# Out-projection taken row tile by row tile, with one buffer record per tile of h

## The chip, the cores and the metric

The kernel runs on one Trainium2 chip, as one program on 8 cores. Each core works on its own part of the batch; the cores exchange nothing. The metric is the device time of the slowest core in microseconds (us). TensorE is PE in the profile (PEld its weight loads), VectorE is DVE, ScalarE is ACT, GpSimd is POOL, SyncE is SP.

## The reference

One layer of a streaming encoder, for 4 prompts of 2048 frames and 8 short samples of 32 frames, model width 2048:

```
h = layer_norm(x, ln_in_g, ln_in_b)
mixed = concat([attention(h), rwkv7(h)]) @ w_out          # 2048 -> 2048
h = layer_norm(ALPHA * h + mixed, ln1_g, ln1_b)           # LN1
f = (gelu(g) * u) @ w_down,  [g ; u] = causal_dwconv3(h @ w_up)
h = layer_norm(ALPHA * h + f, ln2_g, ln2_b)
```

Attention is a sliding window over 64-frame chunks, rwkv7 a delta-rule state scan. The change is in the second and third lines: the out-projection, the residual and LN1.

## The kernel before

Each core runs the sequence of one prompt (2048 frames) in four groups of 512 frames, `for gi in range(ngroups)`; group 3 also holds the 32 sample frames. A group goes through its stages one after the other: input norm to `hT` (feature-major, bf16), attention and rwkv into `mixT` (feature-major, bf16), then out-projection and LN1, then the FFN. Group 0 stops ahead of the out-projection. Group 1 needs LN1 only for its last row tile of 128 frames (the FFN's convolution looks back two frames). Groups 2 and 3 do all: four row tiles in group 2, five in group 3, the fifth of 32 rows.

The order of work is written out by hand. Every `op(engine, fn, r=..., w=...)` appends to that engine's stream, so an engine runs its operations in the order of the code. `Sched._needs` puts waits ahead of an operation: for the last writer of each buffer that it reads, and for the last writer and all readers of each that it writes. A `Buf` is the unit of this, whatever part of the tile is touched. One `op` on TensorE is a whole group of matmuls. A buffer of a new scope inherits, in `grave`, the last uses of all buffers of closed scopes, and its first write waits for them. `bank()` hands out the eight PSUM banks in turn.

Weights are loaded by `Prefetch`, which issues on POOL's queue, converting float32 to bf16, and keeps as many loads ahead as it has slots; a load into a used slot waits for the matmuls that read it.

Out-projection and LN1 before: `Z` holds all row tiles in float32. The outer loop goes over the four blocks of 512 output columns, with two slots `wos` of 2 MB for `w_out`; the inner loop goes over the row tiles. A block matmul is 16 matmuls of 512 columns and four of 128 columns that add ALPHA times the residual from `hT`; ScalarE or VectorE copies its bank to `Z`. After all blocks, tile by tile: `ln_stats` (four statistics on VectorE, one square root on ScalarE and small operations), one ScalarE pass that normalises the tile to bf16 (`xnb`), and `to_feature_major`: 16 transposes on TensorE into four banks, and 16 scale-and-shift copies into `h1T`, four by ScalarE, four by VectorE, and again. `h1T` is `hT` under another name: the result overwrites the input.

The FFN then opens a scope with its own slots for `w_dn` (two loads of 2 MB on POOL's queue) and streams `w_up` through the three slots `wsl` behind them on the same queue. In group 2 its first matmuls need `h1halo`, copied from group 1's tile.

Of the kernel before, what the change touches and what calls it, by code (L numbers as in the profile page):

```python
# [7 lines left out]
BF16 = mybir.dt.bfloat16  # L8
AF = mybir.ActivationFunctionType
# [6 lines left out]
D = 2048  # L16
NT = 2048
GT = 512
# [208 lines left out]
def build(debug=None, ngroups=NG, stop=None):  # L227
# [5 lines left out]
    scope_bufs = [[]]  # L233
# [9 lines left out]
    def sb(name, shape, dt=F32):  # L243
        uid[0] += 1
        name = "%s_u%d" % (name, uid[0])
        h = stack[-1].enter_context(nc.sbuf_tensor(name, list(shape), dt))
        b = Buf(name, grave)
        scope_bufs[-1].append(b)
        return T(h, b)
# [16 lines left out]
    def op(eng, fn, r=(), w=()):  # L266
        S.op(eng, fn, [t.b for t in r], [t.b for t in w])
# [23 lines left out]
    w_outd = din("w_out", [4, 128, 16, 512])  # L291
# [190 lines left out]
    for gi in range(ngroups):  # L482
# [5 lines left out]
        with scope():  # L488
# [640 lines left out]
            with scope():  # L1129
# [7 lines left out]
                        n += 1  # L1137
                ntl = n
                with scope():
                    Z = sb("Z", [128, ntl, D])  # L1140
                    wos = Prefetch(Slots("wos", [128, 16, 512], 2), [w_outd[b_] for b_ in range(4)])
                    for blk in range(4):
                        wt = wos.next()
                        for (sg, ti, rows, idx) in post_tiles:
                            c0 = sg.off + ti * 128
                            pb = bank()

                            def mm(e, pb=pb, wt=wt, c0=c0, rows=rows, blk=blk):
                                r_ = None
                                for kc in range(16):  # L1150
                                    e.matmul(pb[:rows, 0:512], mixT[:, kc, c0:c0 + rows], wt[:, kc, :], start=(kc == 0), stop=False)
                                for j in range(4):
                                    r_ = e.matmul(pb[:rows, j * 128:(j + 1) * 128], hT[:, blk * 4 + j, c0:c0 + rows], aidentb, start=False, stop=(j == 3))
                                return r_
                            op("pe", mm, r=[mixT, hT, wt, cb], w=[pb])
                            if (idx + blk) % 2 == 0:
                                op("act", lambda e, pb=pb, idx=idx, rows=rows, blk=blk: e.copy(Z[:rows, idx, blk * 512:(blk + 1) * 512], pb[:rows, 0:512]), r=[pb], w=[Z])
                            else:
                                op("dve", lambda e, pb=pb, idx=idx, rows=rows, blk=blk: e.tensor_copy(Z[:rows, idx, blk * 512:(blk + 1) * 512], pb[:rows, 0:512]), r=[pb], w=[Z])
                    xnbs = [sb("xnb1_0", [128, D], BF16), sb("xnb1_1", [128, D], BF16)]  # L1160
                    for k_, (sg, ti, rows, idx) in enumerate(post_tiles):
                        zt = T(Z.h[:, idx, :], Z.b)
                        mv = ln_stats(zt, rows, "l1")
                        xnb = xnbs[k_ % 2]
                        op("act", lambda e, zt=zt, xnb=xnb, mv=mv, rows=rows: e.activation(
                            xnb[:rows, :], zt[:rows, :], AF.Identity, bias=mv[:rows, 3:4], scale=mv[:rows, 2:3]), r=[Z, mv], w=[xnb])
                        to_feature_major(xnb, rows, h1T, sg.off + ti * 128, V_L1G, V_L1B)
                dump("h1T%d" % gi, h1T, h1T[:], [128, 16, TG])
                if gi == 1:
                    op("dve", lambda e: e.tensor_copy(h1halo[:], h1T[:, :, GT - 2:GT]), r=[h1T], w=[h1halo])  # L1170
                    continue
                if stop == "ln1":
                    continue
                with scope():
# [15 lines left out]
                    def emit_up(pi):  # L1190
                        aT = actT[pi % 2]
                        for j in range(4):
                            for gvx in range(2):
# [14 lines left out]
                                for sg in segs:  # L1208
                                    T_ = sg.T
                                    pb = bank()  # L1210

                                    def mm(e, pb=pb, wt=wt, sg=sg, T_=T_):
                                        r_ = None
                                        for kc in range(16):
                                            r_ = e.matmul(pb[:, 0:T_], wt[:, kc, :], h1T[:, kc, sg.off:sg.off + T_], start=(kc == 0), stop=(kc == 15))
                                        return r_
                                    op("pe", mm, r=[wt, h1T], w=[pb])
                                    uo = sg.uoff
                                    cs = slice(sg.off, sg.off + T_)
                                    op("act", lambda e, pb=pb, uo=uo, T_=T_, U=U: e.copy(U[:, uo + 2:uo + 2 + T_], pb[:, 0:T_]), r=[pb], w=[U])  # L1220
                                    op("dve", lambda e, uo=uo, U=U, sg=sg, ft=ft: e.tensor_copy(U[:, uo:uo + 2], sg.cvc[:, ft, :]), r=[sg.cvc], w=[U])
                                    op("dve", lambda e, uo=uo, U=U, sg=sg, ft=ft, T_=T_: e.tensor_copy(sg.cvc[:, ft, :], U[:, uo + T_:uo + T_ + 2]), r=[U], w=[sg.cvc])
                                    op("act", lambda e, uo=uo, U=U, T_=T_, acc=acc, cs=cs, ft=ft: e.activation(
                                        acc[:, cs], U[:, uo + 2:uo + 2 + T_], AF.Identity, bias=cvb[:, ft:ft + 1], scale=cvw[:, ft, 2:3]), r=[U, cvb, cvw], w=[acc])
                                    op("dve", lambda e, uo=uo, U=U, T_=T_, acc=acc, cs=cs, ft=ft: e.scalar_tensor_tensor(
                                        acc[:, cs], U[:, uo + 1:uo + 1 + T_], cvw[:, ft, 1:2], acc[:, cs], ALU.mult, ALU.add), r=[U, cvw, acc], w=[acc])
                                    op("dve", lambda e, uo=uo, U=U, T_=T_, acc=acc, cs=cs, ft=ft: e.scalar_tensor_tensor(
                                        acc[:, cs], U[:, uo:uo + T_], cvw[:, ft, 0:1], acc[:, cs], ALU.mult, ALU.add), r=[U, cvw, acc], w=[acc])
                                    if gvx == 0:
                                        op("act", lambda e, acc=acc, cs=cs: e.activation(acc[:, cs], acc[:, cs], AF.Gelu), r=[acc], w=[acc])  # L1230
                                    else:
                                        op("dve", lambda e, cs=cs, aT=aT, j=j: e.tensor_tensor(aT[:, j, cs], accs[(j % 2) * 2][:, cs], accs[(j % 2) * 2 + 1][:, cs], ALU.mult),
                                           r=[accs[(j % 2) * 2], accs[(j % 2) * 2 + 1]], w=[aT])

                    def emit_down(pi):
                        aT = actT[pi % 2]
                        wd = wds.next()
                        for (sg, ti, rows, idx) in post_tiles:
                            c0 = sg.off + ti * 128
                            for cb4 in range(4):  # L1240
                                pb = bank()

                                def mmd(e, pb=pb, wd=wd, c0=c0, rows=rows, cb4=cb4, aT=aT, pi=pi):
# [5 lines left out]
                                        for j in range(4):  # L1249
                                            r_ = e.matmul(pb[:rows, j * 128:(j + 1) * 128], h1T[:, cb4 * 4 + j, c0:c0 + rows], aidentb, start=False, stop=(j == 3))  # L1250
                                    return r_
                                op("pe", mmd, r=[aT, wd, h1T, cb], w=[pb])
                                if pi == 0:
                                    op("act", lambda e, pb=pb, idx=idx, rows=rows, cb4=cb4: e.copy(R[:rows, idx, cb4 * 512:(cb4 + 1) * 512], pb[:rows, 0:512]), r=[pb], w=[R])
                                else:
# [252 lines left out]
```

How the kernel before makes its waits and increments, by code:

```python
    def _needs(self, eng, reads, writes):  # L90
        need = {}
        wd = self.waited[eng]
        def add(kc):
            k, c = kc
            if k[0] == "E" and k[1] == "pe" and eng == "pe":
                return
            if wd.get(k, 0) >= c:
                return
            if need.get(k, 0) < c:
                need[k] = c
        for b in reads:
            if b.w is not None:
                add(b.w)
        for b in writes:
            if b.w is not None:
                add(b.w)
            for k, c in b.r.items():
                add((k, c))
        st = self.streams[eng]
        for k, c in need.items():
            wd[k] = c
            sem = self.sems[k]
            st.append(lambda e, sem=sem, c=c: e.wait_ge(sem, c))
# [9 lines left out]
    def op(self, eng, fn, reads=(), writes=()):  # L124
# [3 lines left out]
        c = self.count[key]  # L128
        sem = self.sems[key]
        rec = _Rec()
        fn(rec)
        calls = rec.calls
        self.streams[eng].append(lambda e, calls=calls, sem=sem: _replay(e, calls).then_inc(sem, 1))
        self.ninst[eng] += 1
        self._mark(key, c, reads, writes)
# [14 lines left out]
    def finish(self):  # L150
        fin = {}
        for k, c in self.final:
            fin[k] = max(fin.get(k, 0), c)
        for k, c in fin.items():
            sem = self.sems[k]
            self.streams["sp"].append(lambda e, sem=sem, c=c: e.wait_ge(sem, c))
        streams = self.streams
        with self.nc.Block() as block:
            @block.tensor
```

## Time and profile before

| | |
|---|---|
| runs (2) | 4308.18 us median, 4307.37 to 4309.0 |
| the profiled execution | 4305.88 us; span of its slowest core (6) 4303.7 us |
| spans of the cores | 4272.7 to 4303.7 us |
| busy: PE, DVE, ACT, POOL | 63%, 45%, 37%, 14% of the span |
| granted clock of TensorE, mean of the core | 0.726 |
| loads of w_out | 12, 2 MB each as bf16 |

A time of the trace counts from the span's start. "Idle before <-releaser" is how long the engine had stood idle ahead of a row, and what ended that. The granted clock is a share of 2.4 GHz: 0.50 is 1.2 GHz and 1.00 is 2.4 GHz. All kernel operations have the line of one helper in the profile, so rows are told apart by tile names: `wos_u` is the slot for `w_out`, `Z_u` the stage's result, `xnb_u` the normalised tile, `hT_u` the feature-major one, `pb` a PSUM bank, `wsl_u` a slot of `w_up`, `cb_u` the identity that transposes and the residual use. Several rows of one kind that follow each other are merged (x16).

### The profile page before, as it was taken

To read this page: it belongs to the slowest core of one execution; us is meant where nothing else is said; L and a number is where in the kernel's file an instruction comes from. 1 tells how busy PE (TensorE), PEld (TensorE's weight loads), DVE (VectorE), ACT (ScalarE), POOL (GpSimd) and SP (SyncE) were. 2 spreads that over 40 slices of the span, in tenths; PEclk is the share of its full clock that TensorE was granted. 3 is DMA by queue.
4 is the path that set the end of the run, shared out by engine and by line. 5 is a ranking of instruction groups with operands and counts; after the bars stand their busy time and mean duration, and the time that the engine had idled before them with its cause. 6 is when DMAs were issued, how large, how long until landed. Compare 5 with 4: busy or idle time off the path is not lost.

```text
span 4303.7 us, 78438 instructions; the slowest of 8 cores (4272.7 to 4303.7 us)
## 1 busy us (share of the span) xinstructions
PE 2722.6 (63%) x26559; PEld 1536.8 (36%) x26744; DVE 1945.9 (45%) x4728; ACT 1605.7 (37%) x3990; POOL 623.5 (14%) x980
## 2 busy tenths in 40 slices
PE   1656266564267656465999915766576708888893
PEld 0334124343142434332444404245345304333341
DVE  3434334342344434323566654444344124566656
ACT  2646236462214545322323221256454124322321
POOL 0323013130001322200001000032221100000000
PEclk9756576565566666577999957575665859998896
DMA  3310242113222102127788723031020435655651
GB/s 73 50 19 14 60 77 39 23 29 61 76 48 40 31 16 36 26 54 137 122 137 139 133 78 69 2 53 19 16 35 7 79 68 84 115 89 95 115 103 43
DMA packets 59175, 270.34 MB, mean 63 GB/s; under 512 B 10144, under 2 KB 13120, under 8 KB 48864
## 3 DMA queue, kind: packets, MB, share of 16 engines
q0 software_dynamic: 47136, 232.35, 31.2%
q1 hardware_dynamic: 11648, 32.98, 2.3%
q8 instruction: 221, 3.62, 0.3%
q14 instruction: 170, 1.39, 0.1%
HBM read 487.98 MB, written 9.65 MB: 116 GB/s over the span
## 4 chain that ended last, share of the span: by engine, by line
PE 38%; ACT 18%; DVE 18%; issue 13%; DMA 7%; POOL 3%; DVEq 1%; ACTq 1%; SPq 0%; POOLq 0%
PE pb L202 38%; DVE acc_u L202 5%; ACT acc_u L202 3%; ACT hT_u L202 2%; DMA wsl_u<-w_up 2%; DVE R_u L202 2%; DMA wos_u<-w_out 2%; DVE hT_u L202 2%; DVE Ub_u L202 1%; ACT xnb_u L202 1%; ACT L202 1%; DVE st_l_u L202 1%; DVE st_in_u L202 1%; ACT Ub_u L202 1%; POOL HAT_p_u L202 1%
## 5 line engine op out<-in xcount | busy, mean ns | idle before, releaser
L202 PE MATMUL pb<-hT_u,wsl_u 128*128 128x512 bf16 (+1 forms) x6124 | 1060.5, 329 | 114.7 <-DMA wsl_u<-w_up 36.1
L202 PEld LDWEIGHTS pb<-hT_u,wsl_u 128*128 128x128 bf16 x6256 | 487.2, 100 | 651.5 <-issue 194.3
L202 PE MATMUL pb<-wds_u,actT_u 128*128 128x512 bf16 (+1 forms) x1548 | 402.0, 412 | 88.0 <-ACT Ub_u L202 77.4
L202 DVE SCALAR_TENSOR_TENSOR acc_u<-Ub_u,cvw_u,acc_u 128x512 f32<-128x512 f32 (+1 forms) x528 | 308.6, 585 | 192.4 <-ACT acc_u L202 164.3
L202 PE MATMUL pb<-cb_u,xnb_u 128*128 128x128 bf16 (+1 forms) x432 | 47.8, 300 | 426.6 <-ACT xnb_u L202 426.6
L202 ACT COPY Ub_u<-pb 128x512 f32<-128x512 f32 (+1 forms) x264 | 116.2, 440 | 459.8 <-PE pb L202 378.3
L202 PEld LDWEIGHTS pb<-wds_u,actT_u 128*128 128x128 bf16 (+1 forms) x1584 | 154.9, 103 | 314.5 <-issue 174.5
L202 DVE TENSOR_TENSOR R_u<-pb,R_u 128x512 f32<-128x512 f32 (+1 forms) x360 | 248.5, 690 | 37.2 <-DVE R_u L202 1.4
L144 POOL DMA_DIRECT2D wsl_u<-w_up x176 | 92.9, 528 | 1056.9 <-PE pb L202 1056.9
L202 ACT ACTIVATE acc_u<-Ub_u,cvb_u,cvw_u 128x512 f32<-128x512 f32 (+1 forms) x264 | 179.4, 680 | 166.8 <-DVE Ub_u L202 165.4
L202 PE MATMUL pb<-Tt_p_u,Lc_p_u 64*64 64x64 bf16 x2560 | 128.8, 236 | 164.5 <-ACT Lc_p_u L202 98.8
L202 DVE TENSOR_TENSOR Tt_p_u<-pb,Tt_p_u 128x256 bf16<-128x256 f32 x320 | 129.3, 421 | 219.1 <-PE pb L202 208.8
L202 PE MATMUL pb<-wos_u,mixT_u 128*128 128x512 bf16 (+1 forms) x623 | 155.0, 403 | 103.4 <-DMA wos_u<-w_out 101.4
L202 PEld LDWEIGHTS pb<-cb_u,xnb_u 128*128 128x128 bf16 (+1 forms) x432 | 41.7, 140 | 432.7 <-issue 432.7
L202 PE MATMUL pb<-tmp_p_u,cst_u 128*128 128x256 f32 x208 | 107.8, 670 | 128.6 <-ACT tmp_p_u L202 77.1
L202 DVE TENSOR_SCALAR hT_u<-pb,vec_u 128x128 bf16<-128x128 f32 (+1 forms) x216 | 86.9, 402 | 222.7 <-ACT hT_u L202 204.0
L202 PEld LDWEIGHTS pb<-Tt_p_u,Lc_p_u 64*64 64x64 bf16 x2560 | 98.7, 141 | 192.7 <-issue 190.2
L202 ACT ACT_TABLE_LOAD x77 | 98.8, 1283 | 131.4 <-DVE mv_l_u L202 82.9
L202 DVE COPY raw_p_u<-carry_p_u 128x1 f32<-128x1 f32 x200 | 30.0, 150 | 258.3 <-ACT raw_p_u L202 257.8
L202 PE MATMUL pb<-wab_u,hT_u 128*128 128x256 bf16 (+1 forms) x816 | 113.0, 307 | 52.8 <-DMA wab_u<-w_att 48.4
L144 POOL DMA_DIRECT2D wsl_u<-w_rw x100 | 54.9, 552 | 631.4 <-PE pb L202 624.8
L202 PE MATMUL pb<-Lc_p_u,Wc_p_u 64*64 64x64 bf16 x2560 | 125.2, 235 | 30.6 <-ACT Wc_p_u L202 23.3
(291 smaller groups left out, 4950.2 us busy)
## 6 DMA issues: line engine op xcount, KB each, us to landing
wsl_u<-w_up POOLq DMA_DIRECT2D x176, 512.0 KB, 6.3
wsl_u<-w_rw POOLq DMA_DIRECT2D x100, 512.0 KB, 6.0
wds_u<-w_dn POOLq DMA_DIRECT2D x22, 2048.0 KB, 15.6
wos_u<-w_out POOLq DMA_DIRECT2D x12, 2048.0 KB, 15.4
xt_u<-xseq SPq DMA_DIRECT2D x16, 1024.0 KB, 4.9
wab_u<-w_att POOLq DMA_DIRECT2D x15, 1024.0 KB, 9.7
y_main<-R_u SPq DMA_DIRECT2D x8, 1024.0 KB, 3.9
g2bc_u<-ln2g SPq DMA_DIRECT2D x2, 1024.0 KB, 7.1
```

Of the source, the lines that this page charges most:

```text
L144: self.streams[eng].append(lambda e, o=out_ap, i=in_ap, sem=sem: e.dma_start(out=o, in_=i).then_inc(sem, 16))
L202: r = getattr(e, name)(*a, **k)
```

## The change

The loops are turned round: row tile outside, block of columns inside, so that each row tile gets its four block matmuls, its copies and its LN1 before the next tile's matmuls are emitted. `w_out` gets four slots and stays whole. `Z` becomes two buffers of one tile. Each row tile of `hT` gets a `Buf` of its own (`hts[idx]`), which starts from the state of `hT`'s; the block matmuls, LN1's output, the halo copy and the FFN's residual name the tile's record, and the up-projection names all of them (`h1_all`). The copies are shared out by `blk % 2` in place of `(idx + blk) % 2`. The matmuls, the statistics and the number of instructions per tile are the same.

```diff
-                    Z = sb("Z", [128, ntl, D])
-                    wos = Prefetch(Slots("wos", [128, 16, 512], 2), [w_outd[b_] for b_ in range(4)])
-                    for blk in range(4):
-                        wt = wos.next()
-                        for (sg, ti, rows, idx) in post_tiles:
-                            c0 = sg.off + ti * 128
+                    hts = {}
+                    for (sg, ti, rows, idx) in post_tiles:
+                        b_ = Buf("hTt%d" % idx)
+                        b_.w = hT.b.w
+                        b_.r = dict(hT.b.r)
+                        scope_bufs[1].append(b_)
+                        hts[idx] = T(hT.h, b_)
+                    h1_all = list(hts.values())
+                    Zs = [sb("Z0", [128, D]), sb("Z1", [128, D])]
+                    wos = Prefetch(Slots("wos", [128, 16, 512], 4), [w_outd[b_] for b_ in range(4)])
+                    wts = [wos.next() for _ in range(4)]
+                    xnbs = [sb("xnb1_0", [128, D], BF16), sb("xnb1_1", [128, D], BF16)]
+                    for k_, (sg, ti, rows, idx) in enumerate(post_tiles):
+                        c0 = sg.off + ti * 128
+                        zt = Zs[k_ % 2]
+                        htile = hts[idx]
+                        for blk in range(4):
+                            wt = wts[blk]
                             pb = bank()
...
-                            op("pe", mm, r=[mixT, hT, wt, cb], w=[pb])
-                            if (idx + blk) % 2 == 0:
...
+                            op("pe", mm, r=[mixT, htile, wt, cb], w=[pb])
+                            if blk % 2 == 0:
...
-                    xnbs = [sb("xnb1_0", [128, D], BF16), sb("xnb1_1", [128, D], BF16)]
-                    for k_, (sg, ti, rows, idx) in enumerate(post_tiles):
-                        zt = T(Z.h[:, idx, :], Z.b)
                         mv = ln_stats(zt, rows, "l1")
                         xnb = xnbs[k_ % 2]
...
-                        to_feature_major(xnb, rows, h1T, sg.off + ti * 128, V_L1G, V_L1B)
+                        to_feature_major(xnb, rows, htile, sg.off + ti * 128, V_L1G, V_L1B)
...
-                    op("dve", lambda e: e.tensor_copy(h1halo[:], h1T[:, :, GT - 2:GT]), r=[h1T], w=[h1halo])
+                    op("dve", lambda e: e.tensor_copy(h1halo[:], h1T[:, :, GT - 2:GT]), r=[hts[3]], w=[h1halo])
...
-                                    op("pe", mm, r=[wt, h1T], w=[pb])
+                                    op("pe", mm, r=[wt] + h1_all, w=[pb])
...
-                                op("pe", mmd, r=[aT, wd, h1T, cb], w=[pb])
+                                op("pe", mmd, r=[aT, wd, hts[idx], cb], w=[pb])
```

## Rows read from the trace of the kernel before

**Rows 1.** The page: shares by engine of the chain that ended last.
```profile
PE 38%; ACT 18%; DVE 18%; issue 13%; DMA 7%; POOL 3%; DVEq 1%; ACTq 1%; SPq 0%; POOLq 0%
```

**Rows 2.** The chain in order of time, group 2: start us, us, what.
```profile
1812.65 15.60 DMA wos_u<-w_out
...
1951.28 34.70 DMA wsl_u<-w_up
```

**Rows 3.** Timeline, group 2: start us, us, engine, operation [idle before <-releaser].
```profile
1812.65 1.13 POOL L144 DMA_DIRECT2D wos_u<-w_out  x2 [0.54 <-POOL mixT_u L202]
...
1828.88 5.91 PE L202 MATMUL pb<-wos_u,mixT_u 128*128 128x512 bf16 x15 [30.12 <-DMA wos_u<-w_out]
...
1842.20 3.62 PE L202 MATMUL pb<-wos_u,mixT_u 128*128 128x512 bf16 x16
...
1845.88 3.62 PE L202 MATMUL pb<-wos_u,mixT_u 128*128 128x512 bf16 x16
...
1899.94 1.87 PE L202 MATMUL pb<-cb_u,xnb_u 128*128 128x128 bf16 x16 [8.80 <-ACT xnb_u L202]
...
1907.12 1.96 DVE L202 TENSOR_SCALAR hT_u<-pb,vec_u 128x128 bf16<-128x128 f32 x4 [2.31 <-ACT hT_u L202]
1909.00 3.07 DVE L202 BATCH_NORM_STATS2 st_l_u<-Z_u 128x6 f32<-128x512 f32 x4
...
1932.00 1.87 PE L202 MATMUL pb<-cb_u,xnb_u 128*128 128x128 bf16 x16 [14.42 <-ACT xnb_u L202]
...
1947.65 1.86 PE L202 MATMUL pb<-cb_u,xnb_u 128*128 128x128 bf16 x16 [13.78 <-ACT xnb_u L202]
...
1950.24 1.05 POOL L144 DMA_DIRECT2D wds_u<-w_dn  x2 [88.42 <-ACT hT_u L202]
```

**Rows 4.** Timeline, group 3, out-projection and LN1.
```profile
3351.80 1.13 POOL L144 DMA_DIRECT2D wos_u<-w_out  x2 [0.54 <-POOL mixT_u L202]
...
3365.84 5.44 PE L202 MATMUL pb<-wos_u,mixT_u 128*128 128x512 bf16 x15 [29.87 <-DMA wos_u<-w_out]
...
3446.64 1.28 ACT L202 ACT_TABLE_LOAD   x1 [7.61 <-DVE mv_l_u L202]
...
3451.01 1.87 PE L202 MATMUL pb<-cb_u,xnb_u 128*128 128x128 bf16 x16 [8.93 <-ACT xnb_u L202]
...
3513.91 0.61 PE L202 MATMUL pb<-cb_u,xnb_u 32*128 32x32 bf16 x16 [13.70 <-ACT xnb_u L202]
```

**Rows 5.** Timeline, group 1, out-projection and LN1.
```profile
1034.98 1.13 POOL L144 DMA_DIRECT2D wos_u<-w_out  x2 [0.83 <-POOL mixT_u L202]
...
1052.05 5.21 PE L202 MATMUL pb<-wos_u,mixT_u 128*128 128x512 bf16 x15 [24.70 <-DMA wos_u<-w_out]
...
1065.01 5.75 PE L202 MATMUL pb<-wos_u,mixT_u 128*128 128x512 bf16 x16 [7.52 <-DMA wos_u<-w_out]
...
1077.14 4.42 PE L202 MATMUL pb<-wos_u,mixT_u 128*128 128x512 bf16 x10 [6.16 <-DMA wos_u<-w_out]
...
1086.86 5.07 PE L202 MATMUL pb<-wos_u,mixT_u 128*128 128x512 bf16 x16 [3.00 <-DMA wos_u<-w_out]
...
1101.04 1.86 PE L202 MATMUL pb<-cb_u,xnb_u 128*128 128x128 bf16 x16 [8.88 <-ACT xnb_u L202]
```

**Rows 6.** Loads of w_out, time to landing: group 2, then group 3.
```profile
DMA to landing us min/median/max: 12.4/15.2/25.3
...
DMA to landing us min/median/max: 12.5/14.2/24.3
```

**Rows 7.** Windows, group 1: busy of PE to POOL, clock, DMA share, GB/s.
```profile
1061.00:1064.00 3.00, 0.00 (x0) 0.00 (x0) 0.00 (x0) 0.00 (x0) 0.00 (x0) 0.76 0.95 147
1064.00:1067.00 3.00, 1.99 (x5) 0.72 (x6) 0.00 (x0) 0.00 (x0) 0.00 (x0) 0.50 1.06 180
1067.00:1070.00 3.00, 3.00 (x10) 1.13 (x9) 0.00 (x0) 0.00 (x0) 0.00 (x0) 0.61 0.97 158
1070.00:1073.00 3.00, 0.98 (x8) 0.45 (x6) 0.00 (x0) 0.58 (x1) 0.53 (x1) 1.00 1.04 169
```

More of the change, by code:

```diff
@@ L1154, in mm @@
                                 return r_
-                            op("pe", mm, r=[mixT, hT, wt, cb], w=[pb])
-                            if (idx + blk) % 2 == 0:
-                                op("act", lambda e, pb=pb, idx=idx, rows=rows, blk=blk: e.copy(Z[:rows, idx, blk * 512:(blk + 1) * 512], pb[:rows, 0:512]), r=[pb], w=[Z])
-                            else:
-                                op("dve", lambda e, pb=pb, idx=idx, rows=rows, blk=blk: e.tensor_copy(Z[:rows, idx, blk * 512:(blk + 1) * 512], pb[:rows, 0:512]), r=[pb], w=[Z])
-                    xnbs = [sb("xnb1_0", [128, D], BF16), sb("xnb1_1", [128, D], BF16)]
-                    for k_, (sg, ti, rows, idx) in enumerate(post_tiles):
-                        zt = T(Z.h[:, idx, :], Z.b)
+                            op("pe", mm, r=[mixT, htile, wt, cb], w=[pb])
+                            if blk % 2 == 0:
+                                op("act", lambda e, pb=pb, rows=rows, blk=blk, zt=zt: e.copy(zt[:rows, blk * 512:(blk + 1) * 512], pb[:rows, 0:512]), r=[pb], w=[zt])
+                            else:
+                                op("dve", lambda e, pb=pb, rows=rows, blk=blk, zt=zt: e.tensor_copy(zt[:rows, blk * 512:(blk + 1) * 512], pb[:rows, 0:512]), r=[pb], w=[zt])
                         mv = ln_stats(zt, rows, "l1")
@@ L1165, in build @@
                         op("act", lambda e, zt=zt, xnb=xnb, mv=mv, rows=rows: e.activation(
-                            xnb[:rows, :], zt[:rows, :], AF.Identity, bias=mv[:rows, 3:4], scale=mv[:rows, 2:3]), r=[Z, mv], w=[xnb])
-                        to_feature_major(xnb, rows, h1T, sg.off + ti * 128, V_L1G, V_L1B)
+                            xnb[:rows, :], zt[:rows, :], AF.Identity, bias=mv[:rows, 3:4], scale=mv[:rows, 2:3]), r=[zt, mv], w=[xnb])
+                        to_feature_major(xnb, rows, htile, sg.off + ti * 128, V_L1G, V_L1B)
                 dump("h1T%d" % gi, h1T, h1T[:], [128, 16, TG])
                 if gi == 1:
-                    op("dve", lambda e: e.tensor_copy(h1halo[:], h1T[:, :, GT - 2:GT]), r=[h1T], w=[h1halo])
+                    op("dve", lambda e: e.tensor_copy(h1halo[:], h1T[:, :, GT - 2:GT]), r=[hts[3]], w=[h1halo])
                     continue
```

## The prediction, made before the change was run

> **What bounds the kernel now.** I read the shares of the chain that ended last first [rows 1]. TensorE heads it with 38%, ScalarE and VectorE have 18% each, waits for issues and transfers 20%: the time is a string of stages, each with its own limit, and the change can only move the stage that it edits. That stage (out-projection and LN1) occurs three times: group 1 with one row tile, group 2 with four, group 3 with five, the fifth of 32 rows. From the first load of w_out to the transposes of the last tile it takes about 66 us (1034.98 to 1101.0), 135.0 us (1812.65 to 1947.65) and 162.1 us (3351.80 to 3513.91): 363 us, 8.4% of the span [rows 3 to 5]. Even a gain of a quarter of it would be about 2%, which is what a measurement of this kernel can tell from no change.
>
> Inside the stage, read from the chain and the timeline of group 2 [rows 2, 3]: TensorE waits 15.6 us for the first block of w_out, then 16 block matmuls run back to back at 3.68 us each (1842.20 to 1845.88). Then TensorE idles 8.80 us until the first tile is normalised, and the tiles follow each other every 15.65 us (1932.00 to 1947.65): statistics on VectorE, normalisation on ScalarE, 16 transposes on TensorE, and 16 scale-and-shift copies that ScalarE and VectorE take by turns in fours. These turns are a serial chain: the last four start at 1907.12 because VectorE waited 2.31 us for ScalarE, and the next tile's statistics start at 1909.00, 9.06 us after the transposes started. The stage ends for its successors not with those copies but with the last transposes: the issues of w_dn at 1950.24 and of w_up behind them wait for the buffers of this stage, and TensorE's next work waits 34.7 us for w_up [rows 2, 3]. So the number to compare is the start of the last tile's transposes.
>
> **The order that the change makes.** It emits, tile by tile: four block matmuls, four copies to Z, statistics, normalisation, transposes, scale-and-shift. On TensorE the transposes of tile k therefore stand ahead of the matmuls of tile k+1, and they wait for the normalised tile. What is queued behind that wait are just the matmuls that were to cover it. Separate buffers per tile remove waits between tiles, but not this order. So the statistics and the normalisation of a tile stay uncovered; only the scale-and-shift copies behind the transposes (about 9 us, against 15 us of matmuls) come to lie beside the next tile's matmuls. In the trace TensorE likewise stands idle 13.8 us before each such transpose and then goes on in emitted order [rows 3]. The Trainium skill ("TensorE: Matmul & The Clock Gate", "Step-by-step: what each phase is for") says that matmuls stay in program order and only weight loads are pulled ahead; that rule speaks against the overlap in the change's name. By it the sum below holds, without it the second rival; no row here has ready matmuls behind a waiting one.
>
> **First tile: the loads.** Before, tile 0 to 3 use block 0 while blocks 1 to 3 arrive. After, tile 0 needs all four blocks. The two extra slots let all four loads be issued at once. The first two land 25.9 us after the first issue in group 2 and 24.9 in group 3 (25.3 and 24.3 for the second, issued 0.6 later) [rows 6]. For the other two the trace has no row with four queued. The nearest is group 1, where the engines never pause (DMA share 0.95 to 1.06) [rows 7] and matmuls on blocks 2, 3 and 4 start 13.0, 12.1 and 9.7 us after the one before [rows 5]. The second load of groups 2 and 3 follows the first, which TensorE's start shows at 15.6 and 13.4 us, by 10.3 and 11.5 us. I take the mean of these five, 11.3 us. Bounds: 9.7 and 13.0. So the fourth lands at 48.5 us (45.3 to 51.9) in group 2 and 47.5 (44.3 to 50.9) in group 3. TensorE starts 0.6 us later (1828.25 to 1828.88) [rows 2, 3]. The blocks after waits took 5.07 to 5.75 us in group 1 (the third is cut into two rows) [rows 5]; I take 6.0 with the four residual matmuls. Then the chain to the transposes, 8.80 us in group 2 [rows 3], with the last copy on VectorE instead of ScalarE 8.9. Tile 0's transposes start at:
> - group 2: 1812.65 + 48.5 + 0.6 + 6.0 + 8.9 = 1876.7;
> - group 3: 3351.80 + 47.5 + 0.6 + 6.0 + 8.9 = 3414.8 (before 3451.01).
>
> **Each later tile.** From transposes to transposes:
> - 16 transposes, 1.7 us (they count 1.87 with their tail in the trace) [rows 3];
> - four blocks at 3.68 us, 14.7 us;
> - the clock, 1.8 us, below;
> - the wait of TensorE from its last matmul to the transposes. The row of group 3 has just this chain: copy on VectorE, statistics, normalisation, 8.93 us, of which 1.28 us is a table load that ScalarE needs once per stage [rows 4]: 7.65 us. A COPY from PSUM caused no load in the trace, so I count none per tile; were it needed, it would be 7 x 1.28 = 9 us.
>
> Sum 25.85 us, in place of the 15.65 us of LN1 and the 14.7 us of matmuls: 4.5 us saved per tile, which has to repay the later start.
>
> **The clock.** After the first block of group 1 TensorE idles 7.52 us; the granted clock is 0.76 over 1061 to 1064, 0.50 (1.2 GHz) when work returns, 0.61 in the next 3 us and 1.00 (2.4 GHz) after that [rows 7]. So in the new order every tile's matmuls begin at the low level. The first block after a wait took 5.91 us busy in group 2 and 5.44 in group 3 for 15 records, against 3.62 at the high level [rows 3, 4]: about 2 us lost. After the 7.52 us wait in group 1, the nearest to 7.65, a block took 5.75, 2.1 lost [rows 5]. Some of the slow stretch falls on the transposes, which count at the low level already. I take 1.8 us; bounds 2.3 (5.91 against 3.62, nothing falls on the transposes) and 0.6 (5.07 against 3.62, less half of the transposes' 1.7). The Trainium skill (same page, "HAM oscillation — how this bites in real kernels") describes a kernel whose every burst began at half clock because a wait stood before it; by that rule alone the term would be of this kind, and the third rival is its extreme.
>
> **Sum.** Group 2: 1876.7 + 3 x 25.85 = 1954.3 against 1947.65: +6.6 us. Group 3: 3414.8 + 4 x 25.85 = 3518.2 against 3513.91: +4.3 us (the tile of 32 rows is taken as a whole one: the columns that stream through TensorE are the same). Group 1 has one tile and nothing to overlap; its loads already follow without a pause: 0, within 3 either way. What follows each stage starts from the last transposes as before, and the per-tile dependencies of the FFN are met long before w_up lands (34.7 us against 9 us of copies); were that cover gone they would cost those 9 us twice. No instruction is added; the two later load issues leave POOL's queue earlier, where only the w_dn and w_up issues stand behind them, and these wait for the stage's end anyhow. Nothing on SP's queue is moved past.
>
> In all +10.9 us. The profiled execution took 4305.88 us (span 4303.7, 2.2 around it), so 4316.8; the median of the runs shown is 2.3 above it: **4319 us**, +0.3%. Bounds: the loads -3.2 to +3.4 in each of the groups 2 and 3, so -6.4 to +6.8; the clock 7 x -1.2 and 7 x +0.5; group 1, 3 either way: 4301 to 4332 if all add up.
>
> **Rivals.**
> 1. *The clock does not fall in the wait (not slower).* If TensorE were still at 2.4 GHz when the transposes come, each of seven tiles saves the 1.8 us and half of its transposes, 0.85 us: -18.6, total -7.7, 4300 us. It decides from 1.6 us per tile. For it: the clock was still 0.76 on average up to 3 us before work returned. Against it: the level had fallen by then [rows 7].
> 2. *The overlap works as named*: matmuls of tile k+1 run in the wait of tile k. Group 2: 1867.8 (end of tile 0's matmuls) + 3 x 16.4 + 7.65 = 1924.7, -23; group 3: 3405.9 + 4 x 16.4 + 7.65 = 3479.2, -35; total -58, 4250 us (16.4 is a tile's matmuls and transposes). Against it stands the order on TensorE.
> 3. *The clock stays low through every tile.* A block then takes twice its 3.68 us; the 28 blocks of the seven later tiles cost 103 us, 90 beyond what I count: 4409 us, +2.4%. It passes 2% from 10.7 us more per tile. Against it: in group 1 the level returned within one block of 6 us, after waits of 3 to 7.5 us [rows 5, 7].
>
> **How the numbers follow.** Forecast 0.80; first rival 0.10; second 0.03; third 0.03; the rest (a transfer or a wait that the trace cannot show) 0.04. Predicted is the forecast's 4319. The range takes in its bounds, the first rival and, above, part of the 9 us of table loads: 4298 to 4336, leaving out about 0.15. Faster by over 2% would need 86 us, more than the second rival gives: 0.01 from the rest. Slower by over 2%: the third rival and some of the rest, 0.04. Within 2%: 0.95.
>
> **What would show it.** In the new profile of group 2: four loads issued together; one wait for w_out of about 48 us from the first issue to the start of the fourth block, cut by three blocks; transposes about 26 us apart with 7 to 8 us of TensorE idle before each, put down to the normalised tile; block matmuls of the next tile beside the scale-and-shift copies; the granted clock dipping at each tile; w_up's wait unchanged near 35 us; last transposes about 6 us later from the first issue. I am wrong if the fourth block lands outside 44 to 52 us, if matmuls start ahead of the waiting transposes, or if the stage loses its table or its clock at every tile.

## The result and the profile after

| | before | after |
|---|---|---|
| median of the comparison | 4310.27 us (11 runs, from 4306.64) | 4355.08 us (12 runs, 4326.29 to 4461.24) |
| ratio | | 1.0072, 95% interval 1.0050 to 1.0094 |
| a second comparison, at another time | 4311.17 us (35 runs, from 4303.60) | 4328.17 us (13 runs, from 4322.57) |
| ratio | | 1.0054, 95% interval 1.0016 to 1.0093 |
| profiled execution | 4305.88 us, span 4303.7 | 4339.57 us, span 4337.8 (core 5) |

The change costs about half a per cent: less than the 2% that count as a difference here, but it puts the time above my 4319 us, and the recorded median lies above my range (4298 to 4336). In some executions of either kernel some cores run longer at a lower granted clock (0.710 on the slowest core of the changed kernel at 4357.95 us, 0.729 at 4326.29 us); the ratios leave out the executions that this lengthens most, the medians none.

Where the 34.1 us between the two profiled spans lie, from the starts of the same instructions in both timelines (first issue of w_out, h1halo's copy or first issue of w_dn, first statistics of LN2):

| stretch, us | before, core 6 | after, core 5 | difference |
|---|---|---|---|
| up to group 1's out-projection | 1035.0 | 1032.6 | -2.4 |
| group 1: out-projection and LN1 | 75.3 | 76.5 | +1.2 |
| to group 2's out-projection | 702.4 | 707.2 | +4.8 |
| group 2: out-projection and LN1 | 137.5 | 144.4 | +6.9 |
| FFN of group 2 | 540.1 | 538.2 | -1.9 |
| to group 3's out-projection | 861.5 | 860.7 | -0.8 |
| group 3: out-projection and LN1 | 163.4 | 169.8 | +6.4 |
| FFN of group 3 | 726.1 | 745.4 | +19.3 |
| LN2 of group 3 and output | 62.4 | 63.0 | +0.6 |

The edited stage is 14.5 us longer. The largest line is one that the change doesn't edit, the FFN of group 3; the end of this section and the experiments come back to it.

The page answers to [rows 1] with this line, the shares by engine of the chain that ended last:

```profile
PE 43%; ACT 17%; DVE 15%; issue 12%; DMA 9%; POOL 3%; DVEq 1%; ACTq 1%; SPq 0%; POOLq 0%
```

TensorE has 43% in place of 38%, DMA 9% in place of 7%, and VectorE 15% in place of 18%. Where the transfers came onto the path shows in the chain in order of time, group 2, core 5 (start us, us, what), which answers to [rows 2]:

```profile
1817.89 49.74 DMA wos_u<-w_out
...
1867.87 5.54 PE pb L202 x20
...
1882.44 17.07 PE pb L202 x96
...
1907.08 18.39 PE pb L202 x96
...
1961.72 35.70 DMA wsl_u<-w_up
```

The wait for w_out on the chain was 15.60 us and is 49.74 us: the fourth load. From then on TensorE's piece of each tile, transposes and the next tile's four blocks (x96), stands on the chain whole, and between the pieces stand only copy, statistics and normalisation. The wait for w_up behind the stage is nearly what it was (35.70 us, 34.70 before). The timeline of the same stretch, which answers to [rows 3]:

```profile
1816.26 2.19 POOL L144 DMA_DIRECT2D wos_u<-w_out  x4 [0.54 <-POOL mixT_u L202]
1832.96 5.78 PE L202 MATMUL pb<-wos_u,mixT_u 128*128 128x512 bf16 x16 [30.60 <-DMA wos_u<-w_out]
...
1846.03 6.07 PE L202 MATMUL pb<-wos_u,mixT_u 128*128 128x512 bf16 x16 [7.06 <-DMA wos_u<-w_out]
...
1858.18 5.12 PE L202 MATMUL pb<-wos_u,mixT_u 128*128 128x512 bf16 x16 [5.86 <-DMA wos_u<-w_out]
...
1867.87 5.30 PE L202 MATMUL pb<-wos_u,mixT_u 128*128 128x512 bf16 x16 [4.35 <-DMA wos_u<-w_out]
...
1877.96 1.28 ACT L202 ACT_TABLE_LOAD   x1 [13.70 <-DVE mv_l_u L202]
...
1882.44 1.86 PE L202 MATMUL pb<-cb_u,xnb_u 128*128 128x128 bf16 x16 [9.04 <-ACT xnb_u L202]
1883.12 2.11 ACT L202 ACTIVATE hT_u<-pb,vec_u 128x128 bf16<-128x128 f32 x4 [0.94 <-PE pb L202]
...
1884.10 4.15 PE L202 MATMUL pb<-wos_u,mixT_u 128*128 128x512 bf16 x16
...
1907.08 1.87 PE L202 MATMUL pb<-cb_u,xnb_u 128*128 128x128 bf16 x16 [7.59 <-ACT xnb_u L202]
...
1908.74 5.46 PE L202 MATMUL pb<-wos_u,mixT_u 128*128 128x512 bf16 x16
...
1933.03 1.87 PE L202 MATMUL pb<-cb_u,xnb_u 128*128 128x128 bf16 x16 [7.58 <-ACT xnb_u L202]
...
1957.97 1.86 PE L202 MATMUL pb<-cb_u,xnb_u 128*128 128x128 bf16 x16 [7.58 <-ACT xnb_u L202]
...
1960.69 1.07 POOL L144 DMA_DIRECT2D wds_u<-w_dn  x2 [142.24 <-ACT hT_u L202]
```

Four issues stand together, tile 0's four blocks wait for one load each, and the fourth starts 51.6 us after the first issue. Then the transposes come every 24.6, 26.0 and 24.9 us, TensorE standing idle 7.6 us before each. Tile 1's matmuls, whose inputs had landed by 1867.6, start at 1884.10, behind tile 0's transposes. The scale-and-shift copies (1883.12 and on) do lie beside those matmuls. The table load comes once. Group 3 on the same core, which answers to [rows 4]:

```profile
3359.61 2.20 POOL L144 DMA_DIRECT2D wos_u<-w_out  x4 [0.54 <-POOL mixT_u L202]
...
3410.60 5.30 PE L202 MATMUL pb<-wos_u,mixT_u 128*128 128x512 bf16 x16 [4.30 <-DMA wos_u<-w_out]
...
3425.45 1.86 PE L202 MATMUL pb<-cb_u,xnb_u 128*128 128x128 bf16 x16 [9.32 <-ACT xnb_u L202]
...
3527.94 0.60 PE L202 MATMUL pb<-cb_u,xnb_u 32*128 32x32 bf16 x16 [7.48 <-ACT xnb_u L202]
```

The granted clock falls in each wait, as in [rows 7]. Windows of 3 us around the waits before tile 0's and tile 1's transposes (busy of PE, PEld, DVE, ACT, POOL, then clock, DMA share, GB/s):

```profile
1879.00:1882.00 3.00, 0.00 (x0) 0.00 (x0) 0.32 (x2) 2.36 (x3) 0.00 (x0) 0.50 0.00 0
1882.00:1885.00 3.00, 2.56 (x19) 2.04 (x20) 0.00 (x0) 1.78 (x5) 0.00 (x0) 0.50 0.00 0
1885.00:1888.00 3.00, 3.00 (x15) 1.36 (x14) 1.64 (x4) 0.74 (x3) 0.00 (x0) 0.97 0.02 5
...
1906.00:1909.00 3.00, 1.92 (x17) 1.84 (x18) 0.00 (x0) 1.99 (x4) 0.00 (x0) 0.50 0.00 0
1909.00:1912.00 3.00, 3.00 (x8) 1.03 (x7) 1.64 (x4) 0.78 (x2) 0.00 (x0) 0.50 0.00 0
1912.00:1915.00 3.00, 3.00 (x17) 1.43 (x16) 0.41 (x1) 2.31 (x5) 0.00 (x0) 0.92 0.01 3
```

It is 0.50 (1.2 GHz) through the transposes and into the first block, and back near 1.00 (2.4 GHz) within that block.

The FFN of group 3: two windows of 340 us, core 5 and then core 1, at about the same distance from its start:

```profile
3840.00:4180.00 340.00, 309.08 (x1705) 129.83 (x1704) 200.68 (x488) 96.08 (x212) 23.74 (x45) 0.78 0.55 100
```

```profile
3820.00:4160.00 340.00, 289.60 (x1744) 125.33 (x1745) 209.22 (x500) 96.43 (x212) 23.73 (x45) 0.88 0.56 100
```

Core 5 gets through 488 VectorE instructions where core 1 gets through 500, with TensorE busy 19.5 us longer at a mean clock of 0.78 in place of 0.88. Cores 4 and 5 take 743.0 and 745.4 us for this FFN, the other six 726.9 to 731.4, the eight cores of before 721.2 to 729.0. So some 15 of the 19.3 us come with a low clock on two cores in this execution, and some 4 us are on every core.

### The profile page after: what moved, and what is told of

Its sections match the earlier page's. It is cut to its first block, busy times and chain, and to the rows that moved or that the text cites. A ratio compares the mean times of both kernels' runs of the same rounds, so it can differ in the third digit from the quotient of the medians.

```text
span 4337.8 us, 78624 instructions; the slowest of 8 cores (4300.9 to 4337.8 us)
## 1 busy us (share of the span) xinstructions
PE 2807.6 (65%) x26744; PEld 1553.2 (36%) x26744; DVE 1947.2 (45%) x4728; ACT 1606.6 (37%) x3990; POOL 623.4 (14%) x980
## 3 DMA queue, kind: packets, MB, share of 16 engines
q8 instruction: 221, 3.62, 0.3%
## 4 chain that ended last, share of the span: by engine, by line
PE 43%; ACT 17%; DVE 15%; issue 12%; DMA 9%; POOL 3%; DVEq 1%; ACTq 1%; SPq 0%; POOLq 0%
PE pb L202 43%; DVE acc_u L202 4%; DMA wos_u<-w_out 3%; ACT acc_u L202 2%; DMA wsl_u<-w_up 2%; DVE R_u L202 2%; DMA wab_u<-w_att 2%; ACT hT_u L202 1%; ACT xnb_u L202 1%; DVE Ub_u L202 1%; DVE st_l_u L202 1%; ACT L202 1%; DVE st_in_u L202 1%; DVE hT_u L202 1%; POOL HAT_p_u L202 1%
## 5 line engine op out<-in xcount | busy, mean ns | idle before, releaser
L202 PE MATMUL pb<-hT_u,wsl_u 128*128 128x512 bf16 (+1 forms) x6256 | 1123.3, 338 | 100.2 <-DMA wsl_u<-w_up 36.9
L202 PE MATMUL pb<-wds_u,actT_u 128*128 128x512 bf16 (+1 forms) x1584 | 411.4, 418 | 62.6 <-ACT Ub_u L202 54.8
L202 PE MATMUL pb<-wos_u,mixT_u 128*128 128x512 bf16 (+1 forms) x640 | 178.0, 441 | 139.0 <-DMA wos_u<-w_out 139.0
L202 PE MATMUL pb<-Tt_p_u,Lc_p_u 64*64 64x64 bf16 x2560 | 128.9, 236 | 164.7 <-ACT Lc_p_u L202 109.3
L202 PEld LDWEIGHTS pb<-wos_u,mixT_u 128*128 128x128 bf16 (+1 forms) x640 | 68.9, 111 | 232.8 <-issue 185.8
```

The costliest lines, as they stand in the source:

```text
L202: r = getattr(e, name)(*a, **k)
```

## The experiments

The theory was that the change costs what its stage shows, by the steps of the prediction: tile 0 waits for the fourth load, and each later tile then goes by TensorE's order. The rivals were that the cost is elsewhere (in the records, in the slots, in other stages), that the loads or the order are not the limit, and that what a better order gains is given back later. Last transposes are counted from the stage's first issue of w_out, mean of the eight cores; "FFN 3" is group 3's FFN from its first matmul with w_up to LN2, range over the cores without a low clock there.

| kernel | ratio to before, 95% interval | group 1 | group 2 | group 3 | FFN 3 |
|---|---|---|---|---|---|
| before | | 65.5 | 133.2 | 161.7 | 690.9 to 694.6 |
| before, again | 1.0000, 0.9968 to 1.0032 | 65.6 | 133.2 | 162.1 | 691.4 to 693.1 |
| records only | 1.0009, 0.9973 to 1.0045 | 65.1 | 133.0 | 161.8 | 691.6 to 694.6 |
| four slots only | 1.0018, 0.9973 to 1.0063 | 65.5 | 132.4 | 162.5 | 692.0 to 695.0 |
| after | 1.0072, 1.0050 to 1.0094 | 65.9 | 141.8 | 166.2 | 695.4 to 696.4 |
| after, again | 1.0054, 1.0016 to 1.0093 | 65.7 | 141.1 | 164.7 | 695.1 to 697.1 |
| after, FFN on all records | 1.0040, 1.0016 to 1.0063 | 65.5 | 141.5 | 165.2 | 695.8 to 697.4 |
| after, order only | 1.0179, 1.0140 to 1.0217 | 66.0 | 167.4 | 198.8 | 696.4 to 697.6 |
| after, one load | 0.9856, 0.9816 to 0.9896 | 40.3 | 116.6 | 141.5 | 691.8 to 693.1 |
| matmuls one tile ahead | 0.9895, 0.9867 to 0.9923 | 65.5 | 119.7 | 133.9 | 693.2 to 695.3 |
| two tiles ahead | 0.9839, 0.9807 to 0.9872 | 65.9 | 105.2 | 120.4 | 691.3 to 694.7 |
| two ahead, two records per tile | 0.9663, 0.9632 to 0.9694 | 65.8 | 99.9 | 114.0 | 691.3 to 693.4 |

**The kernel before and the changed kernel, once more.** No edit.

> The kernel before, unchanged, to see how far the stages scatter from one profiled execution to the next. In the changed kernel's trace the code between LN1 of group 1 and the first w_out load of group 2, which is the same in both kernels, took 706.6 us as a mean over the 8 cores against 701.8 before, and the FFN of group 3 took 729 against 725 on the die with the undisturbed clock. Theory 'stage' (the change costs what its own stage shows, 13.8 us as a mean over the cores, and these other differences are scatter between executions): here these stretches come out anywhere in 700 to 708 and 721 to 731, the ratio is 1.000. Theory 'elsewhere' (the change costs time outside its stage): they repeat 701 to 703 and 724 to 726, the ratio is 1.000.

> The changed kernel once more. Theory 'stage': the out-projection and LN1 stage takes 144 to 146 us in group 2 and 166 to 170 in group 3 on every core; with the granted clock at its two usual levels the time is 13 to 16 us above the kernel before (ratio 1.003 to 1.004), and what is above that comes with a granted clock of 0.81 in the FFN of group 3. Theory 'elsewhere': the stretch between LN1 of group 1 and the first w_out load of group 2 is again near 706.6 and the FFN of group 3 near 729, and the ratio is 1.005 or more even where the clock shows no 0.81.

Before: 4318.03 us, ratio 1.0000. After: 4328.17 us, ratio 1.0054. The stages repeat within 1.5 us, and the longer FFN of group 3 repeats too: from the first issue of w_dn it takes 728.3 us as the mean of the cores, against 724.7. The stretch ahead of group 2's out-projection does not repeat: 703.5 us against 703.9, so the +4.8 us of the table above did not come back, and theory 'elsewhere' holds for that FFN alone. Medians scatter as well: the two of the changed kernel, 4355.08 and 4328.17 us, lie further apart than the whole effect. The lowest times here, 4302.75 and 4322.57, stand 19.8 us apart.

**The records alone, the slots alone.** The order of before, with either part of the change:

```diff
-  op("pe", mm, r=[mixT, hT, wt, cb], w=[pb])
+  op("pe", mm, r=[mixT, hts[idx], wt, cb], w=[pb])
```

(and the tiles' records where LN1 writes and where the halo copy and the FFN read), and in the other kernel

```diff
-  wos = Prefetch(Slots("wos", [128, 16, 512], 2), ...)
+  wos = Prefetch(Slots("wos", [128, 16, 512], 4), ...)
```

> The kernel before with the per-tile records of h alone: loops, slots and Z as before. The stage's order on each engine is that of before; only waits can differ. Theory 'stage': 0 us, ratio 0.999 to 1.001, the stage 135.8 and 163.0 us as before. Theory 'elsewhere' in the form that the records cost: the extra waits on five records in the up-projection show as 4 us in the FFN of group 3 and 5 us ahead of group 2's w_out loads, ratio 1.002.

> The kernel before with four slots for w_out in place of two, all else as before: four loads are issued together, but the block-outer order stays. Theory 'stage': tile 0 still starts at block 0, so the matmuls hide the later loads as before and groups 2 and 3 do not change (135.8 and 163.0 us); group 1, whose loads already follow without a pause, gives 0 to -3 us: ratio 0.999 to 1.000. Theory 'elsewhere' in the form that four loads in flight disturb the neighbours' transfers: group 1's or 2's stage gets longer by 3 us or more.

The ratios are 1.0009 and 1.0018, both with 1 in the interval, and the stages stay within 1 us of before. Neither part shows a cost or a gain by itself in the old order, so the loss sits with the order or in combination with it.

**The order without the records.** The changed kernel with one record for all of h:

```diff
-  hts[idx] = T(hT.h, b_)
+  hts[idx] = hT
...
-  h1_all = list(hts.values())
+  h1_all = [hT]
```

> The changed kernel without its per-tile records: the out-projection still goes tile by tile with four slots of w_out, but h and h1 keep one record for all tiles, in this stage and in the FFN. Theory 'records cover the copies': in the changed kernel the scale-and-shift copies of tile k (about 9 us from the transposes on) lie beside the matmuls of tile k+1 because each tile has its own record; with one record the matmuls wait for those copies, and a later tile takes 9.0 + 14.7 + 1.8 + 7.6 = 33 us instead of 25. Expected: first tile as in the changed kernel, last transposes about 164 us after the first issue in group 2 (changed kernel 142) and about 200 us in group 3 (168); about 53 us more than the changed kernel, ratio to before about 1.016. Rival 'the records change nothing' (alone they changed nothing in the kernel before): the matmuls run beside the copies anyway, last transposes within 5 us of the changed kernel, ratio 1.003 to 1.004.

The timeline of group 2, core 7, from tile 0's transposes on:

```profile
1879.37 1.87 PE L202 MATMUL pb<-cb_u,xnb_u 128*128 128x128 bf16 x16 [9.04 <-ACT xnb_u L202]
1888.67 5.28 PE L202 MATMUL pb<-wos_u,mixT_u 128*128 128x512 bf16 x16 [7.44 <-DVE hT_u L202]
...
1912.80 1.86 PE L202 MATMUL pb<-cb_u,xnb_u 128*128 128x128 bf16 x16 [7.59 <-ACT xnb_u L202]
```

A second wait stands in each tile, 7.44 us for the scale-and-shift copies (hT_u), and a tile takes 33.4 us. The last transposes come 26 and 33 us later than in the changed kernel, and the time is 4384.21 us, 1.0179 (expected 1.016). So the records do what the change says of them: they hide the copies, 58 us over seven tiles. They were worth nothing in the old order because there all block matmuls are emitted ahead of the first scale-and-shift copy.

**One load.** The changed kernel with block 0 used four times:

```diff
-  wos = Prefetch(Slots("wos", [128, 16, 512], 4), [w_outd[b_] for b_ in range(4)])
-  wts = [wos.next() for _ in range(4)]
+  wos = Prefetch(Slots("wos", [128, 16, 512], 1), [w_outd[0]])
+  wts = [wos.next()] * 4
```

> The changed kernel with only block 0 of w_out loaded, into one slot, and used for all four blocks (three of the four loads of each out-projection are left out, so what it computes is another thing). Everything else, the order on TensorE too, is as in the changed kernel. Theory 'loads': in the changed kernel the first tile waits for the fourth block, which starts 51.6 us after the first issue in group 2; with one load the four blocks of tile 0 run from about 14 to 16 us on and end near 33 us instead of 57. Expected: last transposes about 24 us earlier in groups 1, 2 and 3 (group 2 about 118 us after the first issue against 141.7 in the changed kernel), each later tile still 25 us with 7.6 us of TensorE idle; about 71 us less than the changed kernel, some 55 us less than before, ratio to before about 0.987. Rival 'the loads are hidden or not the cost': tile 0 is held by something else; no more than 10 us less than the changed kernel, ratio 1.002 to 1.004.

```profile
1785.75 0.60 POOL L144 DMA_DIRECT2D wos_u<-w_out  x1 [0.54 <-POOL mixT_u L202]
...
1800.00 5.28 PE L202 MATMUL pb<-wos_u,mixT_u 128*128 128x512 bf16 x16 [28.14 <-DMA wos_u<-w_out]
...
1805.34 3.62 PE L202 MATMUL pb<-wos_u,mixT_u 128*128 128x512 bf16 x16
...
1825.58 1.86 PE L202 MATMUL pb<-cb_u,xnb_u 128*128 128x128 bf16 x16 [9.04 <-ACT xnb_u L202]
...
1902.36 1.86 PE L202 MATMUL pb<-cb_u,xnb_u 128*128 128x128 bf16 x16 [7.58 <-ACT xnb_u L202]
```

These are group 2 on core 5. The blocks run back to back, the first transposes come 39.8 us after the issue in place of 66.2, and the last 116.6 in place of 141.7; groups 1 and 3 are 25.6 and 24.7 us shorter too (means). Between first and last transposes lie 76.8 us, as in the changed kernel (75.5): the loads set the start and nothing behind it. The ratio is 0.9856 (expected 0.987). This prices the loads at some 25 us in each of the three stages; it is no version of the kernel.

**The matmuls one tile ahead.** The changed kernel, in another order of emission. `mm_blk` holds the matmuls of one block, `cp_blk` its copy to `Zs`, `norm` the statistics and the normalisation, all as they were:

```diff
-  for k_, (sg, ti, rows, idx) in enumerate(post_tiles):
...
+  for blk in range(4):
+      cp_blk(0, blk, mm_blk(0, blk))
+  for k_ in range(nt_):
+      nx = [mm_blk(k_ + 1, blk) for blk in range(4)] if k_ + 1 < nt_ else []
+      norm(k_)
+      for blk, pb in enumerate(nx):
+          cp_blk(k_ + 1, blk, pb)
...
+      to_feature_major(xnbs[k_ % 2], rows, hts[idx], sg.off + ti * 128, V_L1G, V_L1B)
```

> The changed kernel with one thing altered: on TensorE the four block matmuls of tile k+1 are emitted ahead of the transposes of tile k (their copies to Z behind the normalisation of tile k). The loads, slots and per-tile records are those of the changed kernel. Theory 'order': the later tiles cost 25 us because TensorE waits 7.6 us for the normalised tile with the next matmuls queued behind that wait; with the matmuls ahead, a tile costs about what the longer of matmuls and LN1 costs, 16 to 18 us, and the clock does not fall between tiles. Expected: last transposes about 120 us after the first issue in group 2 (changed kernel 141.7, before 135.0) and about 137 us in group 3 (168 and 162): about 52 us less than the changed kernel, about 40 us less than before, ratio to before about 0.991. Rival 'order is not the limit' (the chain of copies, statistics and normalisation on VectorE and ScalarE sets the tile's 25 us): last transposes within 5 us of the changed kernel, ratio about 1.003 to 1.004.

```profile
1866.25 3.62 PE L202 MATMUL pb<-wos_u,mixT_u 128*128 128x512 bf16 x16
...
1880.96 1.06 PE L202 MATMUL pb<-cb_u,xnb_u 128*128 128x128 bf16 x16
1881.85 3.62 PE L202 MATMUL pb<-wos_u,mixT_u 128*128 128x512 bf16 x16
...
1930.40 1.86 PE L202 MATMUL pb<-cb_u,xnb_u 128*128 128x128 bf16 x16 [15.62 <-ACT xnb_u L202]
```

Group 2, core 5. From tile 1 on every block takes 3.62 us, and the transposes of tile 0 take no wait and 1.06 us: the clock stays at 1.00 (2.4 GHz) until the last tile, whose transposes wait 15.62 us and take 1.86. Nothing but the emission order differs from the changed kernel (on ScalarE and VectorE too, where tile k+1's copies to `Zs` now stand ahead of tile k's scale-and-shift copies), and the last transposes come 22.1 and 32.3 us earlier. 4269.01 us, 0.9895 (expected 0.991).

**Two tiles ahead.** The first two tiles take each block as it lands; then the matmuls go two tiles ahead and the normalisation one. The copies to `Zs` are shared out by `(k_ + blk) % 2` here:

```diff
+  for blk in range(4):
+      for k_ in range(min(2, nt_)):
+          cp_blk(k_, blk, mm_blk(k_, blk))
+  norm(0)
+  for k_ in range(nt_):
+      nx = [mm_blk(k_ + 2, blk) for blk in range(4)] if k_ + 2 < nt_ else []
+      if k_ + 1 < nt_:
+          norm(k_ + 1)
+      for blk, pb in enumerate(nx):
+          cp_blk(k_ + 2, blk, pb)
...
+      to_feature_major(xnbs[k_ % 2], rows, hts[idx], sg.off + ti * 128, V_L1G, V_L1B)
```

> The first two tiles take each block of w_out as it lands (block outer, tile inner), then the matmuls run two tiles ahead of the transposes and the normalisation one tile ahead; per-tile records and four slots as in the changed kernel. Theory: the wait for four loads now covers two tiles' matmuls and the rest goes by LN1's own 15.65 us per tile. Expected: last transposes about 107 us after the first issue in group 2 and about 126 us in group 3; about 63 us less than before, 4248 us, ratio 0.985. Rival 'given back': what the stage gains the following wait for w_up or the FFN of group 3 takes back (that FFN has taken 3 to 4 us more in the changed kernel), and only about 35 us are left, ratio about 0.992.

```profile
1843.84 3.61 PE L202 MATMUL pb<-wos_u,mixT_u 128*128 128x512 bf16 x16 [2.98 <-DMA wos_u<-w_out]
1847.51 3.62 PE L202 MATMUL pb<-wos_u,mixT_u 128*128 128x512 bf16 x16
...
1920.44 1.87 PE L202 MATMUL pb<-cb_u,xnb_u 128*128 128x128 bf16 x16 [14.42 <-ACT xnb_u L202]
```

Group 2, core 5: two blocks run on the second load, and TensorE waits 2.98 us for it where it waited 7.06 in the changed kernel. The last transposes come at 105.2 and 120.4 us (expected 107 and 126), and the gain isn't given back: the FFN takes what it took before. 4240.04 us, 0.9839 (expected 0.985). The shared loads, the second tile ahead and the earlier normalisation came in one edit; what each gives was not measured.

**Two records per tile.** As the last, with `hts[idx]` a pair of records, for even and odd quarters of the width, in LN1 and in the LN of the input:

```diff
-  hts[idx] = T(hT.h, b_)
+  hts[idx] = twin("hTt%d_" % idx)
...
-  def to_feature_major(xnb, rows, dstT, col0, gcol, bcol):
+  def to_feature_major(xnb, rows, dst2, col0, gcol, bcol, join=None):
...
+      dstT = dst2[q4 % 2]
```

> As the kernel with matmuls two tiles ahead, and in addition each row tile of h and of h1 has two records, one for the even and one for the odd quarters of its columns, so that ScalarE and VectorE write their scale-and-shift copies side by side instead of in turns; in LN1 and in the LN of the input. Theory 'turns': the 16 copies of a tile take 8.4 us because the two engines take turns on one record, and LN1's 15.65 us per tile would fall to about 11.5 us; 17 tiles of the input LN and 10 of LN1 give about 70 us beyond what the order gives. Expected: about 130 us less than before, about 4175 us, ratio about 0.97. Rival 'the turns are not the limit' (statistics on VectorE, or the loads of the input, set the period): no more than 10 us better than the kernel with matmuls two tiles ahead.

```profile
1862.21 4.04 DVE L202 TENSOR_SCALAR hT_u<-pb,vec_u 128x128 bf16<-128x128 f32 x8 [3.37 <-PE pb L202]
1862.29 4.33 ACT L202 ACTIVATE hT_u<-pb,vec_u 128x128 bf16<-128x128 f32 x8
```

Group 2, core 5. The 16 copies of a tile now take 4.4 us, side by side, where they went in four turns from 1883.12 to beyond 1891 in the changed kernel. The stretch up to group 1's out-projection is 1002 us (mean of the cores; 1031 before). 4170.33 us, 0.9663 (expected 0.97): 3.4% below the kernel before, the best version of this study. Most of what it adds to the last kernel lies outside the edited stage: the three stretches that hold the LN of the input are 58 us shorter, the three of out-projection and LN1 16 us.

**The FFN's dependencies.** The 3 to 4 us in group 3's FFN might come from a list that the change edits there. Of the two, the up-projection's still names all of h, as before; this is the other:

```diff
-  op("pe", mmd, r=[aT, wd, hts[idx], cb], w=[pb])
+  op("pe", mmd, r=[aT, wd] + h1_all + [cb], w=[pb])
```

> The changed kernel with one list of dependencies altered: in the FFN the matmuls with w_dn depend on the records of all row tiles instead of on that of their own tile, as they did on the one record of the kernel before. Theory 'dependencies of the FFN': the 3 to 4 us that the FFN of group 3 takes longer in the changed kernel (695.1 to 697.1 us on undisturbed cores from the first matmul with w_up, 690.9 to 694.6 before) come from that list; expected here 692 to 693 us, ratio to before about 1.003. Rival 'not the list' (what the stage ahead leaves behind shifts the FFN's start pattern): still 695 to 697 us, ratio 1.003 to 1.005. In both cases the stages are those of the changed kernel.

4326.90 us, 1.0040; the FFN still takes 695.8 to 697.4 us. That theory falls.

## Why the prediction missed, step by step

**Right: what bounds the stage, and the order.** TensorE takes its work as emitted: tile 1's ready matmuls stood behind tile 0's waiting transposes (1884.10 behind 1882.44), and the kernel with the matmuls one tile ahead shows the price of it. The Trainium skill ("TensorE: Matmul & The Clock Gate", "Step-by-step: what each phase is for") says that matmuls stay in program order; this trace agrees, with 9.04 us of idle ahead of the transposes while the next matmuls' inputs were there (the last load by 1867.6). The second rival (the overlap works as named, 4250 us) describes that kernel (4269.01 us) rather than this change.

**Right: the size of the stage.** By terms, in the profiled execution:

| term | forecast | measured |
|---|---|---|
| first issue to the start of the fourth block, group 2 | 49.1 us (45.9 to 52.5) | 51.6 |
| the same, group 3 | 48.1 (44.9 to 51.5) | 51.0 |
| fourth block to the first transposes | 14.9 | 14.6, 14.9 |
| TensorE's wait per later tile | 7.65 | 7.48 to 7.59 |
| a later tile, transposes to transposes | 25.85 | 25.2, 25.6 (means of 3 and 4) |
| of that the clock | 1.8 (0.6 to 2.3) | 1.2, 1.7 (tile less wait, 14.7 and 1.7) |
| last transposes after the first issue, group 2 | 141.6 | 141.7 |
| the same, group 3 | 166.4 | 168.3 |

The loads were 2.5 and 2.9 us longer and a later tile 0.7 and 0.2 us cheaper than I took them, which by luck cancels in group 2 and leaves 1.9 us in group 3. Over the eight cores the fourth block starts 51.0 and 49.2 us after the first issue. The first rival (no fall of the clock) is out by the windows at 0.50, the third (low through every tile) by the return within a block. Group 1 cost 0.4 us. Over eight cores the stages took 13.5 us more than before (0.4 + 8.6 + 4.5), 10.6 in the second pair of traces (0.1 + 7.9 + 2.6), against my 10.9. In group 2 it came out above +6.6 because I had compared with one core of before, core 6, whose 135.0 us is the longest of eight with a mean of 133.2.

**Where it failed.** Two steps failed, and each left out a term. The first is "What follows each stage starts from the last transposes as before", with its nothing for the FFN. That holds for the fill behind the stage (35.70 us for w_up), and not for the FFN of group 3, which takes 3 to 4 us more on the cores without a low clock in all traces of the changed kernel (means of 695.9 and 696.1 us in two traces, 692.8 and 692.2 before); LN2 and output take 0.4 more. With the stages that makes 15 to 17 us as a mean of the cores, where I had 10.9. The lowest times of the three comparisons stand 18.5 to 19.7 us apart, and the ratios give 17, 23 and 31 us (4310.07 x 0.0040, 4311.17 x 0.0054, 4310.27 x 0.0072).

This term alone leaves the time inside my range, as the medians of the other two comparisons show (4328.17 us, and 4326.90 with the FFN on all records). The second step took it out: "the median of the runs shown is 2.3 above it" carries one execution over to the median as if every execution had the same clock. In the profiled execution 15 of the 34 us come with two cores at 0.81 in one FFN, and such cores stand behind the recorded median of 4355 us too, by the sentence under the first table; the first ratio makes 4341 us. The two runs shown of before, 1.6 us apart, had let me take the median for a fixed quantity; my range was built from the terms of the stage alone. Whether the edit has a part in that clock was not tested; the second comparison of the same program came out at 4328.17 us.

**Left open.** What lengthens the FFN of group 3. Its instructions come in the same order. It isn't the list of records (695.8 to 697.4 without it), nor the records or the slots in the old order (691.6 to 695.0). Without the records it is there (696.4 to 697.6); with one load it is gone (691.8 to 693.1), with another order on TensorE nearly or wholly (693.2 to 695.3, 691.3 to 694.7). So, by one or two traces of each, it goes with the changed kernel's order on TensorE and its four loads together. Of the 3.5 us (mean of the cores, two traces of either kernel) some 2.5 have come 111 us into that FFN, when the last of the 20 copies from a bank into `R_u` starts. By what path wasn't found, and 4 us are a tenth of a per cent.

## What to carry to other kernels

Finer dependency records let work overlap only if the order in which it is emitted lets an engine reach that work: before you count an overlap, write down what stands on the waiting engine between the wait and the work that is to cover it. Here one record per tile was worth nothing in the old order, 58 us in the new one, and the new order still lost, until the same matmuls were emitted one or two tiles ahead (-1.05% and -1.6%). And turning a loop so that its first turn needs all weights puts all loads ahead of the first result, here 25 us per stage. Letting the first two turns share each load as it lands is the way that the two-tiles-ahead kernel takes; its part of that kernel's gain was not measured by itself.

## What the runs showed of the hardware

The clock records of these traces hold a level beside 0.50 and 1.00. In the changed kernel's profiled execution cores 4 and 5 stood at it for some 340 us in the FFN of group 3, with TensorE busy; three windows of core 5 there:

```profile
4100.00:4103.00 3.00, 3.00 (x27) 1.49 (x26) 1.88 (x8) 1.57 (x4) 0.53 (x1) 0.81 1.22 239
4103.00:4106.00 3.00, 2.90 (x12) 1.05 (x11) 1.58 (x3) 1.02 (x3) 0.00 (x0) 0.81 0.91 186
4106.00:4109.00 3.00, 1.87 (x7) 0.63 (x8) 1.10 (x6) 1.59 (x4) 0.00 (x0) 0.81 1.03 218
```

In this FFN it comes on pairs of neighbouring cores: 4 and 5 here, 0 and 1 with four slots only and with one load, 2 and 3 with the order alone, each time with the FFN 13 to 30 us longer on those cores than on the others. Four of the twelve traces have it there, one of them in the old order, so the edit is no condition for it; a second trace of the changed kernel doesn't have it there. What sets it was not tried.
